# First expert stage of a two-block model on one Trainium2 core: the first turn written out ahead of the loop without a combine, the last turn written out behind it without a gather

## The chip, the cores and the metric

The kernel runs on one core of one Trainium2 chip. The metric is the time of one execution on the device, in microseconds (us). A core has five engines with programs of their own: TensorE (PE, matrix products into the eight banks of PSUM), VectorE (DVE), ScalarE (ACT), GpSimd (POOL) and SyncE (SP, which here issues transfers from HBM). They wait for each other by counting semaphores. Each engine has a sequencer that works through its program ahead of the units behind it.

## The reference, cut to what matters

The whole reference is two transformer blocks over 256 tokens of width 1024, all in float32. The first block ends in a hierarchical mixture of experts: a token picks one of 4 groups and in it 2 of 8 experts, so 2 of 32. This is the part that the change touches:

```python
def _hier_moe(h, rt_g, rt_g_b, rt_e, rt_e_b, ex_gate, ex_up, ex_down):
    ...
    wts = jax.nn.softmax(top_val, axis=-1) * p_top
    ...
    def expert_block(args):
        idx, w, e = args
        xb = tok_pad[idx]
        hb = jax.nn.silu(xb @ ex_gate[e]) * (xb @ ex_up[e])
        return (hb @ ex_down[e]) * w[:, None]
    ...
```

An expert maps its tokens from 1024 to 512 twice (gate and up), multiplies silu(gate) by up, and maps the result back to 1024 (down). The outputs are weighted and added up by token. The second block has latent attention, a dense feed-forward, a gated delta-rule layer and a second mixture of 8 experts; the change does not touch it.

## The kernel before, in words

The first expert stage is called "moe1" in the code. It handles the 32 experts in 16 turns of two. Where no expert has more than 64 tokens, which a branch on a value computed at run time decides (`moe_pe`, L2630, and its fellows), the stage gives each expert 64 places, so that the two experts of a turn fill the 128 partitions. Choosing and returning tokens is done with matrix products:

- `pick_dve` (L2375) compares ranks with places and makes two matrices of 256 tokens by 128 places: `pickG` of zeros and ones for the next turn (L2365 by way of `is_mine_dve`), and `pickW` with the weights of this turn (L2365, L2382).
- `gather_pe` (L2316) multiplies the tokens by `pickG`, 16 products at L2321 into banks 4 and 5. ScalarE copies the result to `xs` (`tokens_act`, L2348, at L2350).
- The gate products (first half) and up products (second half) run at L2406 into banks 6 and 7. ScalarE takes the silu (L2441), VectorE multiplies by up (L2456).
- PE turns the hidden values (L2414, four transposes) and `pickW` (L2418, two transposes). ScalarE copies the turned hidden values to `hid` (L2444), VectorE the turned `pickW` to `spread` (L2386).
- The down products run at L2427 into banks 4 and 5. VectorE copies them to `ys` (L2388).
- `combine_pe` (L2327) multiplies `ys` by `spread`, 8 products at L2332, and adds them to the sums of all tokens, which stay in banks 0 to 3 throughout the stage.

Each engine's program has one loop of 16 passes (L2397, L2437, L2450). PE's order in a pass is: gate and up of this turn, gather for the next turn, combine of the turn before, transposes, down. In the first pass `ys` and `spread` have been set to zero (L2370, L2371), so the combine adds zeros. In the last pass the gather collects tokens for a turn that does not exist. One more gather stands ahead of the loop and one more combine, which closes the sums, behind it.

The weights come in units of 2 MB, six to a turn, into six slots (`ex_sp`, L2138). SyncE issues the next turn's unit into a slot once the products that read the slot are counted: gates after the gate products, ups after the up products, downs after the down products. The loads of the following stage wait for the last down products of this one (`released`, L300, and L325). Behind the stage, PE takes a far branch past the other form of the stage (L2634), the sums go into the residual (L1997), and a normalization begins (L849).

The functions that the change touches, and what calls them:

Of the kernel before, what the change touches and what calls it, by code (L numbers as in the profile page):

```python
# [173 lines left out]
def along(ap, n):  # L174

    return ap.unsqueeze(len(ap.shape)).broadcast_to(list(ap.shape) + [n])


def over(ap, n, axis=1):

    shape = list(ap.shape)
    return ap.unsqueeze(axis).broadcast_to(shape[:axis] + [n] + shape[axis:])


def build(nc, A, out, const_at):

    ctx = ExitStack()
    S = Sems(nc, ctx)
# [36 lines left out]
    def const(name, parts=P):  # L225
        at, w = const_at[name]
        return consts[0:parts, at:at + w]
# [12 lines left out]
    pe, dve, act, pool, sp = nc.tensor, nc.vector, nc.scalar, nc.gpsimd, nc.sync  # L240
# [47 lines left out]
    def unit(u, k, n):  # L288

        return ring[slot(u)][:, 0:k * n].rearrange("p (k n) -> p k n", k=k)  # L290
# [36 lines left out]
    def arrived(u, i=0, eng=pe):  # L327

        eng.wait_ge(landed[slot(u)], i * 16 + 16 * loads_of_slot(u))
# [1677 lines left out]
    COUNT = {"moe1": N_EXP1, "ffn": 2, "moe2": N_EXP2}  # L2007
# [22 lines left out]
    pickG = slots.take(2, P)  # L2030
# [94 lines left out]
    def ptile(name, t, n):  # L2125

        return slice(t, n * P, n) if name == "moe1" else slice(t * P, (t + 1) * P)
# [188 lines left out]
    def gather_pe(name, at, also=None):  # L2316

        pe.wait_ge(S["pick_" + name], at)
        for k in range(KT):
            for tt in range(2):  # L2320
                ins = pe.matmul(PS[:, 4 + k // 4, (k % 4) * P:(k % 4 + 1) * P], htok[:, tt, k * P:(k + 1) * P],  # L2321
                                pickG[:, tt, :], start=tt == 0, stop=tt == 1)
                if tt == 0 and also is not None:
                    ins.then_inc(also, 1)
        ins.then_inc(S["gathered_" + name], 1)

    def combine_pe(name, at, closes=False):  # L2327

        pe.wait_ge(S["spread_" + name], at)
        pe.wait_ge(S["ys_" + name], at)  # L2330
        for m in range(KT):
            ins = pe.matmul(PS[:, m // 2, (m % 2) * N:(m % 2 + 1) * N], ys[:, m * P:(m + 1) * P], spread, start=False,  # L2332
                            stop=closes, skip_group_check=True)
            if closes and m % 2:
                ins.then_inc(S["experts"], 1)

    def as_they_lie_pe():
# [6 lines left out]
    def with_tokens_pe(name):  # L2344

        gather_pe(name, 1)

    def tokens_act(name, at):  # L2348
        act.wait_ge(S["gathered_" + name], at)
        act.activation(xs, PS[:, 4:6, :].rearrange("p b (k s) -> p (b k) s", s=P), ACT.Copy).then_inc(S["xs_" + name], 1)  # L2350
# [10 lines left out]
    def is_mine_dve(buf, e0, PG):  # L2361

        cap = P // PG
        slot = over(over(const("iota")[:, 0:cap], PG), 2)
        return dve.tensor_tensor(buf.rearrange("p t (m s) -> p t m s", s=cap), slot,  # L2365
                                 along(rank[:, :, bass.ds(e0, PG)], cap), ALU.is_equal)

    def first_pick_dve(name, PG):
        is_mine_dve(pickG, 0, PG).then_inc(S["pick_" + name], 1)
        dve.memset(ys, 0.0).then_inc(S["ys_" + name], 1)  # L2370
        dve.memset(spread, 0.0).then_inc(S["spread_" + name], 1)  # L2371
        if name in LAST_ADA:
            ada_group_dve(LAST_ADA[name])

    def pick_dve(name, at, e0, PG, next_PG):  # L2375

        w = pickW.rearrange("p t (m s) -> p t m s", s=P // PG)
        dve.wait_ge(S["gathered_" + name], at)
        is_mine_dve(pickG, e0 + PG, next_PG).then_inc(S["pick_" + name], 1)
        is_mine_dve(pickW, e0, PG).then_inc(S["pickw_" + name], 1)  # L2380
        dve.wait_ge(S["pickw_" + name], at * 2 - 1)
        dve.tensor_tensor(w, w, along(Wt[:, :, bass.ds(e0, PG)], P // PG), ALU.mult).then_inc(S["pickw_" + name], 1)  # L2382

    def outputs_dve(name, at, downs):
        dve.wait_ge(S["turned_" + name], at)
        dve.tensor_copy(spread, PS[:, 7, 0:N]).then_inc(S["spread_" + name], 1)  # L2386
        dve.wait_ge(S["weights_used"], downs)
        dve.tensor_copy(ys, PS[:, 4:6, :].rearrange("p b n -> p (b n)")).then_inc(S["ys_" + name], 1)  # L2388
# [3 lines left out]
    def ex_pairs_pe(name):  # L2392
        FT, cap = sum(SPLIT[name]), CAP[name]
        F = FT * P
        pair = [slice(m * cap, (m + 1) * cap) for m in range(2)]
        with_tokens_pe(name)
        with pe.Fori(0, COUNT[name] // 2) as i:  # L2397
            at = i + 1
            pe.wait_ge(S["xs_" + name], at)
            pe.wait_ge(S["spread_" + name], at)  # L2400
            for j in range(2):
                for m in range(2):
                    arrived(U[name] + 3 * m + j, i)
                for k in range(KT):
                    for m in range(2):
                        ins = pe.matmul(PS[pair[m], 6 + j, :], xs[:, k, pair[m]], unit(U[name] + 3 * m + j, KT, F)[:, k, :],  # L2406
                                        start=k == 0, stop=k == KT - 1)
                ins.then_inc(S["pair_" + name], 1)
            pe.wait_ge(S["ys_" + name], at)
            gather_pe(name, at + 1, S["gate_up"])  # L2410
            combine_pe(name, at)
            pe.wait_ge(S["hidden"], i * (2 * FT) + (ex_tiles[name] + 2 * FT))
            for f in range(FT):
                ins = pe.transpose(PS[:, 6, f * P:(f + 1) * P], htk[:, ptile(name, f, FT)], ident)  # L2414
            ins.then_inc(S["pair_turned_" + name], 1)
            pe.wait_ge(S["pickw_" + name], at * 2)
            for tt in range(2):
                ins = pe.transpose(PS[:, 7, tt * P:(tt + 1) * P], pickW[:, tt, :], ident)  # L2418
            ins.then_inc(S["turned_" + name], 1)
            pe.wait_ge(S["xs_" + name], at + 1)  # L2420
            pe.wait_ge(S["hid_" + name], at)
            for m in range(2):
                arrived(U[name] + 3 * m + 2, i)
            for f in range(FT):
                for j in range(2):
                    for m in range(2):
                        ins = pe.matmul(PS[pair[m], 4 + j, :], hid[:, f, pair[m]],  # L2427
                                        unit(U[name] + 3 * m + 2, FT, D)[:, f, j * 512:(j + 1) * 512], start=f == 0,
                                        stop=f == FT - 1)
                        if f == FT - 1 and j == 1:  # L2430
                            ins.then_inc(S["weights_used"], 1)
        combine_pe(name, COUNT[name] // 2 + 1, True)

    def ex_pairs_act(name):
        FT = sum(SPLIT[name])
        tokens_act(name, 1)
        with act.Fori(0, COUNT[name] // 2) as i:  # L2437
            act.wait_ge(S["pair_" + name], i * 2 + 1)
            for t in range(2 * FT):
                at = slice(t * C, (t + 1) * C)  # L2440
                act.activation(sil_pair[:, at], PS[:, 6, at], ACT.Silu).then_inc(S["silu"], 1)  # L2441
            tokens_act(name, i + 2)
            act.wait_ge(S["pair_turned_" + name], i + 1)
            act.activation(hid[:, 0:FT, 0:P], PS[:, 6, :].rearrange("p (f s) -> p f s", s=P), ACT.Copy)\  # L2444
               .then_inc(S["hid_" + name], 1)

    def ex_pairs_dve(name):
        FT = sum(SPLIT[name])
        first_pick_dve(name, 2)
        with dve.Fori(0, COUNT[name] // 2) as i:  # L2450
            pick_dve(name, i + 1, i * 2, 2, 2)
            dve.wait_ge(S["pair_" + name], i * 2 + 2)
            for t in range(2 * FT):
                at = slice(t * C, (t + 1) * C)
                dve.wait_ge(S["silu"], i * (2 * FT) + (ex_tiles[name] + t + 1))
                dve.tensor_tensor(htk[:, at], sil_pair[:, at], PS[:, 7, at], ALU.mult).then_inc(S["hidden"], 1)  # L2456
            outputs_dve(name, i + 1, i * 2 + (downs_before[name] + 2))

    FT2 = sum(SPLIT["moe2"])
    TILES2 = ex_tiles_of("moe2")  # L2460
# [29 lines left out]
    def narrow_hidden_pe(i, at, rounds):  # L2490
# [11 lines left out]
        for t, (t0, n) in enumerate(TILES2):  # L2502
            for b, what in enumerate(("gate", "up")):
# [13 lines left out]
                if t == 2 and b == 0:  # L2517
                    turn_tile(1)
        combine_pe("moe2", at)
        pe.wait_ge(S["hid_moe1"], i * 3 + (N_EXP1 // 2 + 2))  # L2520
        gather_pe("moe2", at + 1)
# [1454 lines left out]
```

## Time and profile before

| | us |
|---|---|
| runs, median of 3 | 2295.32 (2290.59 to 2296.18) |
| the profiled execution, its own time | 2285.66 |
| its span, first to last instruction | 2283.9 |
| PE busy in the span | 2088.2 (91%) |
| PE weight loads busy | 1446.8 (63%) |
| DVE busy | 777.0 (34%) |
| ACT busy | 423.2 (19%) |
| bytes moved | 512.06 MB, mean 224 GB/s |

The rows further down come from the one profiled execution. Times in them are us from the start of the span. A matmul's end is modelled, and PE overlaps one matmul with the next, so sums of single durations exceed the time taken; the chain of waits gives the pieces without overlap. A product of the kernel stands in the trace as two matmuls, each with its weight load. The first expert stage runs from about 644 us (its first gather) to about 1126 us (the last combine).

### The profile page before, as it was taken

How to read it: one execution, taken by the hardware profiler on the slowest of the kernel's cores; microseconds unless marked ns; L12 is line 12 of the kernel's file. 1: busy time of each engine (PE TensorE's matmuls, PEld its weight loads, DVE VectorE, ACT ScalarE, POOL GpSimd, SP SyncE). 2: the span in 40 equal slices, each digit the busy share in tenths (PEclk: the TensorE clock that was granted, in tenths of full speed). 3: DMA queues.
4: the chain of work that ended last, by engine and by line, in shares of the span. 5: the costliest groups of instructions: out<-in, count | busy, mean ns of one | idle time of the engine just before them, and what ended most of it. 6: DMA issues, size and time to landing. Idle time of an engine off the chain costs nothing.

```text
span 2283.9 us, 32229 instructions
## 1 busy us (share of the span) xinstructions
PE 2088.2 (91%) x13918; PEld 1446.8 (63%) x13918; DVE 777.0 (34%) x1632; ACT 423.2 (19%) x880; POOL 38.1 (2%) x34
## 2 busy tenths in 40 slices
PE   7999886887999999999899899999888889999998
PEld 4554664677744444444475688887677778648844
DVE  3494478456411111111233345315564320001001
ACT  2200244221311111111234300003412110000001
POOL 1000200000000000000000000000000000000000
PEclk9999987698989999999999999999997789999999
DMA  9610004203579999999666169743200077899696
GB/s 328 231 37 1 1 1 147 77 2 150 193 285 424 427 428 428 426 426 425 274 237 221 57 256 350 285 182 141 75 1 1 1 276 256 312 412 351 253 344 246
DMA packets 161957, 512.06 MB, mean 224 GB/s; under 512 B 9022, under 2 KB 32365, under 8 KB 149165
## 3 DMA queue, kind: packets, MB, share of 16 engines
q1 hardware_dynamic: 146352, 480.52, 53.9%
q10 hardware_dynamic: 15485, 29.77, 3.5%
q8 instruction: 96, 1.57, 0.3%
q14 instruction: 24, 0.20, 0.0%
HBM read 509.22 MB, written 1.05 MB: 223 GB/s over the span
## 4 chain that ended last, share of the span: by engine, by line
PE 84%; DVE 7%; ACT 4%; DMA 3%; issue 2%; SPq 0%; POOL 0%; ACTq 0%; DVEq 0%; POOLq 0%
PE PS L388 33%; PE PS L2406 10%; PE PS L2427 5%; PE PS L2560 4%; PE PS L2321 4%; PE PS L2332 4%; PE PS L2245 3%; DMA work<-in_moe_w_gate_up_dram 3%; PE PS L2511 2%; PE PS L2888 1%; PE PS L857 1%; PE PS L629 1%; PE PS L637 1%; PE PS L849 1%; PE PS L1668 1%
## 5 line engine op out<-in xcount | busy, mean ns | idle before, releaser
L388 PE MATMUL PS<-hT,work 128*128 128x256 f32 x1440 | 328.5, 389 | 4.5 <-ACT hT L919 4.0
L388 PEld LDWEIGHTS PS<-hT,work 128*128 128x128 f32 x1440 | 278.9, 195 | 49.7 <-issue 9.8
L388 PE MATMUL PS<-work 128*128 128x256 f32 (+2 forms) x768 | 239.4, 472 | 2.4 <-DVE work L1976 1.5
L2406 PE MATMUL PS<-work,sq 128*64 128x512 f32 x1024 | 222.6, 592 | 1.3 <-ACT sq L2350 1.3
L388 PEld LDWEIGHTS PS<-work 128*128 128x128 f32 (+1 forms) x768 | 147.8, 193 | 91.6 <-issue 74.8
L388 PE MATMUL PS<-sq,work 128*128 128x128 f32 x1408 | 162.2, 279 | 12.0 <-DMA work<-in_moe_w_gate_up_dram 12.0
L388 PEld LDWEIGHTS PS<-sq,work 128*128 128x128 f32 x1408 | 161.8, 196 | 14.0 <-DMA work<-in_moe_w_gate_up_dram 13.0
L2406 PEld LDWEIGHTS PS<-work,sq 128*64 128x64 f32 x1024 | 76.2, 137 | 144.4 <-issue 144.4
L2427 PE MATMUL PS<-work 128*64 128x512 f32 x512 | 113.4, 595 | 12.0 <-ACT work L2444 12.0
L2560 PE MATMUL PS<-work 128*64 128x512 f32 (+1 forms) x352 | 114.4, 593 | 2.0 <-ACT work L2590 2.0
L2388 DVE COPY work<-PS 128x1024 f32<-128x1024 f32 x22 | 26.9, 1224 | 232.4 <-PE PS L2427 119.1
L2321 PEld LDWEIGHTS PS<-work,xc 128*128 128x128 f32 x768 | 87.8, 192 | 14.3 <-issue 13.5
L2321 PE MATMUL PS<-work,xc 128*128 128x128 f32 x768 | 91.4, 277 | 0.0
L2332 PE MATMUL PS<-work 128*128 128x256 f32 x384 | 87.2, 380 | 2.9 <-DVE work L2388 2.9
L2560 PEld LDWEIGHTS PS<-work 128*64 128x64 f32 (+1 forms) x352 | 46.1, 163 | 66.2 <-issue 66.2
L2427 PEld LDWEIGHTS PS<-work 128*64 128x64 f32 x512 | 36.6, 137 | 78.5 <-issue 78.5
L2511 PE MATMUL PS<-work,sq 128*64 128x512 f32 (+1 forms) x384 | 76.9, 558 | 5.8 <-issue 3.4
L2456 DVE TENSOR_TENSOR work<-work,PS 128x64 f32<-128x64 f32 x128 | 18.2, 215 | 184.2 <-PE PS L2406 184.2
L2332 PEld LDWEIGHTS PS<-work 128*128 128x128 f32 x384 | 71.1, 190 | 14.5 <-issue 5.8
L2245 PE MATMUL PS<-work 128*128 128x256 f32 x352 | 76.3, 379 | 0.0
L2245 PEld LDWEIGHTS PS<-work 128*128 128x128 f32 x352 | 66.9, 190 | 9.1
L1997 DVE SCALAR_TENSOR_TENSOR xT<-PS,mod,xT 128x256 f32<-128x256 f32 x48 | 21.6, 481 | 128.5 <-PE PS L388 91.2
(588 smaller groups left out, 2329.2 us busy)
## 6 DMA issues: line engine op xcount, KB each, us to landing
work<-in_ex_gate_dram SPq DMA_DIRECT2D x32, 2048.0 KB, 12.2
work<-in_ex_up_dram SPq DMA_DIRECT2D x32, 2048.0 KB, 15.2
work<-in_ex_down_dram SPq DMA_DIRECT2D x32, 2048.0 KB, 10.8
work<-in_moe_w_gate_up_dram SPq DMA_DIRECT2D x32, 2048.0 KB, 10.4
work<-in_moe_w_down_dram SPq DMA_DIRECT2D x16, 2048.0 KB, 13.8
work<-in_ada_w_dram ACTq DMA_DIRECT2D x14, 2048.0 KB, 11.4
work<-in_moe_w_gate_up_dram SPq DMA_DIRECT2D x16, 1536.0 KB, 13.2
work<-in_ada_w_dram SPq DMA_DIRECT2D x10, 2048.0 KB, 11.8
```

What stands on the lines that cost most here:

```text
L388: ins = pe.matmul(outp, lhs, rhs, start=n == 0, stop=n == len(pairs) - 1, **kw)
L629: ins = pe.matmul(ada_rows_at(n)[0][32 * j:32 * j + 32, :], cond[:, 4 * q + j, :], w[:, 4 * q + j, :], start=q == 0, stop=q == 1)
L637: ins = pe.matmul(o, ada_rows_at(n)[1][:, m * P:(m + 1) * P], const("sel")[:, v:v + nv], start=True, stop=True)
L849: ins = pe.matmul(PS[:, banks[0], 0:N], ones, src[:, k, :], start=k == 0, stop=k == kt - 1)
L2245: ins = pe.matmul(PS[:, m // 2, (m % 2) * N:(m % 2 + 1) * N], wd[:, t, m * P:(m + 1) * P], hidden_of(k, t0 + t), start=opens and m % 2 == ...
L2321: ins = pe.matmul(PS[:, 4 + k // 4, (k % 4) * P:(k % 4 + 1) * P], htok[:, tt, k * P:(k + 1) * P], pickG[:, tt, :], start=tt == 0, stop=tt ...
L2332: ins = pe.matmul(PS[:, m // 2, (m % 2) * N:(m % 2 + 1) * N], ys[:, m * P:(m + 1) * P], spread, start=False, stop=closes, skip_group_check ...
L2388: dve.tensor_copy(ys, PS[:, 4:6, :].rearrange("p b n -> p (b n)")).then_inc(S["ys_" + name], 1)
L2406: ins = pe.matmul(PS[pair[m], 6 + j, :], xs[:, k, pair[m]], unit(U[name] + 3 * m + j, KT, F)[:, k, :], start=k == 0, stop=k == KT - 1)
L2427: ins = pe.matmul(PS[pair[m], 4 + j, :], hid[:, f, pair[m]], unit(U[name] + 3 * m + 2, FT, D)[:, f, j * 512:(j + 1) * 512], start=f == 0, ...
L2511: ins = pe.matmul(PS[pair2[m], 6 + b, 0:n * P], xs[:, k, pair2[m]], unit(us[m], KT, n * P)[:, k, :], start=k == 0, stop=k == KT - 1)
L2560: ins = pe.matmul(PS[mine, 4 + b, :], hid[:, f, mine], unit(u, n, D)[:, f - t0, b * 512:(b + 1) * 512], start=f == 0, stop=f == FT2 - 1)
```

## The change

The body of the loop becomes a function `turn` on PE, ScalarE and VectorE. PE calls it once ahead of the loop for turn 0 with `first=True`, which leaves the combine out, in a loop for turns 1 to 14, and once behind the loop for turn 15 with `closing=True`. The closing turn has no gather, no wait for the copy of its tokens, and its combine counts one up on the semaphore `gate_up` for each of 8 products, which the gather did otherwise. ScalarE runs a loop of 15 passes and then the closing turn without the copy of tokens. VectorE runs a loop of 15 passes and then the closing turn without the pick for a next turn. SyncE is as before.

```diff
-    def combine_pe(name, at, closes=False):
+    def combine_pe(name, at, closes=False, also=None):
...
-            if closes and m % 2:
+            if also is not None:
+                ins.then_inc(also, 1)
+            elif closes and m % 2:
                 ins.then_inc(S["experts"], 1)
...
-        is_mine_dve(pickG, e0 + PG, next_PG).then_inc(S["pick_" + name], 1)
+        if next_PG:
+            is_mine_dve(pickG, e0 + PG, next_PG).then_inc(S["pick_" + name], 1)
...
-        with_tokens_pe(name)
-        with pe.Fori(0, COUNT[name] // 2) as i:
+        last = COUNT[name] // 2 - 1
+
+        def turn(i, first=False, closing=False):
             at = i + 1
...
-            gather_pe(name, at + 1, S["gate_up"])
-            combine_pe(name, at)
+            if not closing:
+                gather_pe(name, at + 1, S["gate_up"])
+            if not first:
+                combine_pe(name, at, also=S["gate_up"] if closing else None)
...
-            pe.wait_ge(S["xs_" + name], at + 1)
+            if not closing:
+                pe.wait_ge(S["xs_" + name], at + 1)
...
-        combine_pe(name, COUNT[name] // 2 + 1, True)
+
+        with_tokens_pe(name)
+        turn(0, first=True)
+        with pe.Fori(1, last) as i:
+            turn(i)
+        turn(last, closing=True)
+        combine_pe(name, last + 2, True)
...
-            tokens_act(name, i + 2)
+            if not closing:
+                tokens_act(name, i + 2)
...
+        tokens_act(name, 1)
+        with act.Fori(0, last) as i:
+            turn(i)
+        turn(last, closing=True)
...
-        with dve.Fori(0, COUNT[name] // 2) as i:
-            pick_dve(name, i + 1, i * 2, 2, 2)
+        last = COUNT[name] // 2 - 1
+
+        def turn(i, next_PG):
+            pick_dve(name, i + 1, i * 2, 2, next_PG)
...
+        with dve.Fori(0, last) as i:
+            turn(i, 2)
+        turn(last, 0)
```

## Rows read from the trace of the kernel before

**Rows 1.** The page, part 4: the chain that ended last, by engine and line.
```profile
PE 84%; DVE 7%; ACT 4%; DMA 3%; issue 2%; SPq 0%; POOL 0%; ACTq 0%; DVEq 0%; POOLq 0%
PE PS L388 33%; PE PS L2406 10%; PE PS L2427 5%; PE PS L2560 4%; PE PS L2321 4%; PE PS L2332 4%; PE PS L2245 3%; DMA work<-in_moe_w_gate_up_dram 3%; PE PS L2511 2%; PE PS L2888 1%; PE PS L857 1%; PE PS L629 1%; PE PS L637 1%; PE PS L849 1%; PE PS L1668 1%
```

**Rows 2.** The chain from 640 to 720 (first turn): start, length, what.
```profile
662.72 3.77 PE PS L2321 x32
666.49 3.46 PE PS L2332 x16
669.94 0.48 PE PS L2414 x4
...
670.45 0.61 ACT work L2444
671.05 0.33 issue
671.38 7.09 PE PS L2427 x32
678.47 13.73 PE PS L2406 x64
```

**Rows 3.** The chain from 1085 to 1180 (last turn).
```profile
1091.19 13.73 PE PS L2406 x64
1104.93 3.77 PE PS L2321 x32
1108.69 3.46 PE PS L2332 x16
...
1113.59 7.13 PE PS L2427 x32
```

**Rows 4.** Timeline of ScalarE, first turn: start, length, what [idle before <-releaser].
```profile
666.52 1.02 ACT L2350 ACTIVATE sq<-PS 128x1024 f32<-128x1024 f32 x1 [9.59 <-PE PS L2321]
```

**Rows 5.** Timelines of ScalarE and VectorE in the last turn.
```profile
1098.10 1.04 ACT L2441 ACTIVATE work<-PS 128x64 f32<-128x64 f32 x8 [13.03 <-PE PS L2406]
...
1105.07 1.14 DVE L2456 TENSOR_TENSOR work<-work,PS 128x64 f32<-128x64 f32 x8 [11.35 <-PE PS L2406]
```

**Rows 6.** Windows: engines' busy us, then PE clock, DMA share, GB/s.
```profile
676.00:678.00 2.00, 2.00 (x12) 0.73 (x10) 0.00 (x0) 0.00 (x0) 0.00 (x0) 1.00 0.65 279
678.00:680.00 2.00, 2.00 (x12) 0.61 (x10) 1.46 (x2) 0.00 (x0) 0.00 (x0) 1.00 0.63 115
680.00:682.00 2.00, 2.00 (x12) 0.75 (x10) 0.86 (x3) 0.00 (x0) 0.00 (x0) 1.00 0.69 279
693.20:722.68 29.48, 28.73 (x152) 14.38 (x152) 3.88 (x15) 3.94 (x11) 0.00 (x0) 1.00 1.00 426
```

**Rows 7.** Two pairs of loads and their landings: ups at 928.1, downs at 1091.2.
```profile
L2160 SPq DMA_DIRECT2D work<-in_ex_up_dram x2: 332/357/382, 928.1 to 928.5; - x2
...
DMA to landing us min/median/max: 15.3/17.6/19.8
...
L2160 SPq DMA_DIRECT2D work<-in_ex_down_dram x2: 332/338/343, 1091.2 to 1091.7; - x2
...
DMA to landing us min/median/max: 9.4/11.6/13.8
```

**Rows 8.** Branches (ns min/median/max), PE behind the stage, packets from 700 to 1060.
```profile
L2397 PEldq COMPARE_BRANCH  x16: 76/208/247, 674.1 to 1116.3; - x16
...
L2634 PEldq COMPARE_BRANCH  x2: 3427/4765/6103, 1122.2 to 2266.8; - x2
...
1128.35 3.72 PE L849 MATMUL PS<-xT,consts 128*128 128x256 f32 x16 [2.54 <-issue]
...
DMA packets 10542, 153.51 MB, mean 426 GB/s; under 512 B 1173, under 2 KB 1173, under 8 KB 1173
...
q1 hardware_dynamic: 10542, 153.51, 100.6%
```

**Rows 9.** Timeline of SyncE: the first load behind the stage.
```profile
1120.73 1.01 SPq L325 DMA_DIRECT2D work<-in_ada_w_dram  x2
```

More of the change, by code:

```diff
@@ L2431, in ex_pairs_pe, with turn @@
                             ins.then_inc(S["weights_used"], 1)
-        combine_pe(name, COUNT[name] // 2 + 1, True)
+        with_tokens_pe(name)
[4 more added lines that the diff above has]
+        combine_pe(name, last + 2, True)
     def ex_pairs_act(name):
         FT = sum(SPLIT[name])
-        tokens_act(name, 1)
-        with act.Fori(0, COUNT[name] // 2) as i:
+        last = COUNT[name] // 2 - 1
+        def turn(i, closing=False):
             act.wait_ge(S["pair_" + name], i * 2 + 1)
@@ L2449, in ex_pairs_dve @@
         first_pick_dve(name, 2)
-        with dve.Fori(0, COUNT[name] // 2) as i:
-            pick_dve(name, i + 1, i * 2, 2, 2)
+        last = COUNT[name] // 2 - 1
+        def turn(i, next_PG):
+            pick_dve(name, i + 1, i * 2, 2, next_PG)
             dve.wait_ge(S["pair_" + name], i * 2 + 2)
```

## The prediction

> **What bounds the kernel now.** I read the chain of waits first: it says which engine ends the span. TensorE (PE) holds 84% of it [rows 1], and the changed stage, the first expert stage, appears there as L2406, L2427, L2321 and L2332. Next I read the chain inside that stage, in its first turn [rows 2] and its last [rows 3], since only those two change. The reader is to see one pattern: gate and up products (13.7 us), the gather for the next turn (3.77), the combine of the turn before (3.46), transposes (0.48), a copy on ScalarE (0.61), 0.33 without a cause shown, down products (7.09). From 678.47 to the next 707.95 a turn takes 29.48 us, and no transfer stands between its pieces. ScalarE and VectorE wait for PE nearly all the time: 13.03 us ahead of the silu, 11.35 ahead of the product with up [rows 5]. So what leaves PE's stream here leaves the stage, if two things don't come in between: ScalarE's copies, and the expert weights, which move at 426 GB/s with the load queues busy all the time [rows 6]. Last I read the landings of the weights [rows 7] and the branches [rows 8].
>
> **First turn: the combine goes.** It multiplies zeros there. Taken out of PE: 8 products, in the trace 16 matmuls, 3.46 us from 666.49 to 669.94 [rows 2]. Not all of that is gained, because the copy of the gathered tokens then stands in the way. Before, ScalarE began it at 666.52 and needed 1.02 us [rows 4], and the combine covered it. Now the transposes follow the gather at once and end at 666.49 + 0.48 = 666.97, while ScalarE is busy to 667.54. Its next copy, the hidden one, starts at about 667.56, ends 0.61 later at 668.17, and the down products start 0.33 after that, at 668.50 instead of 671.38: 2.88 us earlier. Bounds: 3.46 if the two copies didn't collide; 2.5 if the loop's start, now between this turn and the next, shows as one more 0.33 gap. I take 2.88, since the copy has a row. The loop's own instructions are register work that PE's sequencer does ahead of time: the first turn's branch took at most 247 ns at 674.1 [rows 8], while the matmuls ended at 678.47. That lead of 4 us hides them; without it they would cost about the branch's 0.2 us, once.
>
> **Do the weights follow?** PE 2.88 us ahead releases every later buffer 2.88 us earlier, but the loads may not come earlier. In the first turn the queue ran dry: 279, 115 and 279 GB/s in the three stretches from 676 to 682, against 426 in a full turn [rows 6]. That is (147 + 311 + 147)/426 x 2 us = 2.84 us of unused load time just ahead of the down weights that PE releases at 678.5. These are now issued at 675.6, so the loads can move by nearly the whole 2.88. And if they did not move at all? The tightest up weights in the rows were issued at 928.5 and landed 19.8 us later, at 948.3 [rows 7]. Their turn starts at 678.47 + 9 x 29.48 = 943.79 and wants them half of 13.73 later, at 950.66; 2.88 earlier is 947.78, so a wait of 0.5 us. The loss from this side is between 0 and 0.5 us; I take 0.
>
> **Last turn: the gather goes, and with it one copy on ScalarE and one pick on VectorE.** On PE that is 16 products, 32 matmuls, 3.77 us (1104.93 to 1108.69) [rows 3]. Its result was never used, but PE waited for its copy. Now the combine runs from 1104.93 to 1108.39. What is late next? The transposes want the hidden values, which VectorE had at 1105.07 + 1.14 = 1106.21 [rows 5]: 2.2 us of slack. ScalarE is idle, so the hidden copy ends at 1108.39 + 0.48 + 0.02 + 0.61 = 1109.50 and the down products start at 1109.83 instead of 1113.59: 3.76 us. They want the last down weights, issued at 1091.7 and landed 13.8 us later, at 1105.4 [rows 7]. With the 2.88 us of the first turn PE wants them at 1106.95: 1.5 us of slack even if the loads come no earlier. I take 3.76, which is also the upper end; the lower one, if these weights took as long as the slowest in rows 7 (19.8 us, to 1111.5), leaves 2.1 us of both gains together.
>
> **Edits at no cost.** The pick on VectorE and the copy (1.02 us on ScalarE [rows 4]) leave engines that wait. A table load on ScalarE may come or go with the written-out turn; it would lie in the wait of 13 us ahead of the silu [rows 5], and without that cover cost its own length, once. The gather's eight counts on one semaphore now come from the last combine's eight products, so its total stays 128, and its next reader is in a much later stage. No wait is added. SyncE's program is the same: behind the stage it waits for the last down products, and the next stage's first loads were issued at 1120.73, when these had ended [rows 9]. They move with PE, and so does what waits for them.
>
> **Sum.** 2.88 + 3.76 = 6.64 us. The profiled execution took 2285.66 (span 2283.9): it becomes 2279.0. The median of the runs, 2295.32, lies 9.66 above the profiled one, 0.4%, which alters a gain of 6.6 by 0.03 at most: 2295.32 - 6.64 = 2288.68.
>
> **Rivals.**
> *The loop no longer returns for free (slower).* The back edge of the loop (L2397) took 76 to 247 ns and no instruction was loaded while it ran: all 10542 packets from 700 to 1060 belong to the weights [rows 8]. A far branch (L2634), which leaves this stage and a later one, took 3427 and 6103 ns, part of it beside a combine, and behind this stage PE idled 2.54 us without a releaser. One written-out turn now stands ahead of the loop, so the loop lies elsewhere in the instruction stream. If its start had to be loaded again at each return, the 14 passes left have 13 returns: 13 x 2.54 = 33.0 us, less 6.64: 26.4 us slower, 2321.7. It outweighs the gain from 0.51 us per return on. Against it: a turn has 152 matmuls and 152 weight loads [rows 6] before as after, and that loop paid nothing. Chance 0.05.
> The Trainium skill, Runtime: NRT & Kernel Launch (Instruction fetch mechanics), speaks for this rival: instructions come in blocks of 256, prefetched in sequence, and a taken branch whose target is outside a window of two blocks stalls. By its window a loop of 304 and more instructions could fit or not, by where it starts, and the sum would be the rival's; the same section gives PE a memory of 2048 instructions, by which the loop always fits and the sum stays mine. The trace agrees with the stall at the far branch (3427 and 6103 ns) and shows none at the old loop's 15 returns.
> *The written-out last turn comes late.* At the loop's end PE enters code that it has not run, while the weights fill the queues. One stall of the far branch's size, 2.54 us, leaves 4.1: 2291.2. For: that stall happened under the same traffic. Against: behind the old loop the combine's matmuls ran on with no such gap, and this code follows in sequence, without a jump. Chance 0.10.
> *The loads end the stage.* If jitter takes the 2.4 us by which the tightest up weights were early (950.66 - 948.3), PE waits and the first turn's gain is eaten: 3.76 left, 2291.6. For: 426 GB/s at full queues. Against: the bound of 0.5 us above. Chance 0.08.
> *The change does less than it says.* A later wait might take back all of it: 2295.3. Only loads with a fixed date could do that, and the next ones are issued on PE's own progress [rows 9]. Chance 0.05.
>
> **How the numbers follow.** My forecast has 0.72. Its gain is 0.29%, beside the 0.3% (6.9 us) that a measurement of this kernel can tell from no change, so the spread of the runs decides: they lie from 2290.59 to 2296.18, the median near the top; from their mean, 2294.0, I would come to 2287.4. I give 0.42 to beyond 0.3% and 0.30 to within. The exit and load rivals (0.18) add 0.03 faster, 0.13 same, 0.02 slower; the fourth 0.03 same, 0.02 slower; the loop 0.05 slower. Together 0.45, 0.46, 0.09. The range takes the forecast with some 5.5 us below for the spread, and reaches up over the middle rivals to no gain: 2283 to 2295.
>
> **What would show it.** Right: the first turn's down products start about 20 us after its gate products (22.6 before), with the two ScalarE copies back to back; turns of 29.48 us with no wait for a load; in the last turn a combine right behind the up products and 18.6 us to the down products (22.4 before); the end of the stage 6.6 us earlier and the rest of the span as long as before. Wrong: a PE wait on the up or down weights, a gap where the loop returns or ends, or branch times of microseconds in turns 2 to 15.

## The result, and the profile after

The changed kernel takes 2279.12 us (median of 20 runs, 2270.06 to 2289.44). The kernel before, now run 20 times as well, takes 2286.68 us (2282.97 to 2297.83). The ratio is 0.9965 with a 95% interval from 0.9952 to 0.9979: a gain of 0.35%, some 8 us. The gain was forecast as 6.64 us, close to this. The time that was forecast, 2288.7, was 9.6 us too long, and its range of 2283 to 2295 missed by 3.9 us: 8.6 of the 9.6 us lie in the time from which the gain was taken off. One later execution of another version, at 2533.79 us and a granted clock of 0.811, was in a slow state and enters none of the figures below.

The profiled execution of the changed kernel took 2288.96 us, span 2287.1, which is *longer* than the profiled one of before (2283.9). So the two traces must be compared piece by piece, not by their ends.

The first turn, in the chain of waits of the changed kernel (start, length, what; L2410 is now the line of gate and up, L2434 that of down, L2352 the copy of the gathered tokens), beside [rows 2]:

```profile
654.76 13.95 PE PS L2410 x64
668.72 3.78 PE PS L2321 x32
...
672.52 1.03 ACT sq L2352
673.56 0.58 issue
674.13 7.09 PE PS L2434 x32
681.22 13.73 PE PS L2410 x64
694.95 3.77 PE PS L2321 x32
698.72 3.46 PE PS L2332 x16
```

The combine is gone, and the copy of the tokens now stands in the chain, as forecast. Down starts 19.37 us after the gate products, 22.62 before: 3.25 us gained. The next turn, which has a combine again at 698.72, is as it was.

The last turn, same view, beside [rows 3]:

```profile
1093.94 13.73 PE PS L2410 x64
1107.68 3.65 PE PS L2332 x16
1111.33 0.48 PE PS L2420 x4
...
1111.84 0.61 ACT work L2459
1112.44 0.04 issue
1112.48 7.14 PE PS L2434 x32
```

No gather, a combine right behind the up products, and down 18.54 us after the gate products instead of 22.40: 3.86 us gained. Ahead of down stands 0.04 us where the loop has 0.33.

ScalarE in the first turn, beside [rows 4]:

```profile
672.52 1.02 ACT L2352 ACTIVATE sq<-PS 128x1024 f32<-128x1024 f32 x1 [9.59 <-PE PS L2321]
673.44 0.59 ACT L2459 ACTIVATE work<-PS 128x512 f32<-128x512 f32 x1
```

The two copies stand back to back. The second starts 0.10 us before the first ends in the trace.

Did the loads follow? The windows of the changed kernel at the place where the queue ran dry before, beside [rows 6] (the last three columns are PE's granted clock, as a share of its full 2.4 GHz, the busy share of the DMA engines, and GB/s):

```profile
678.00:680.00 2.00, 2.00 (x12) 0.86 (x10) 0.00 (x0) 0.00 (x0) 0.00 (x0) 1.00 1.05 451
680.00:682.00 2.00, 2.00 (x12) 0.81 (x10) 0.73 (x1) 0.00 (x0) 0.00 (x0) 1.00 0.94 401
682.00:684.00 2.00, 2.00 (x12) 0.75 (x10) 1.58 (x4) 0.00 (x0) 0.00 (x0) 1.00 1.03 434
```

Before it was 279, 115 and 279 GB/s: the gap in the load stream has closed. The last down weights landed in time, beside [rows 7]: issued by 1094.4 and landed at most 14.9 us later, so by 1109.3, against 1112.48.

```profile
L2160 SPq DMA_DIRECT2D work<-in_ex_down_dram x2: 333/376/420, 1094.0 to 1094.4; - x2
...
DMA to landing us min/median/max: 10.5/12.7/14.9
```

The loop's returns and the far branch of the changed kernel by their lines (ns min/median/max), and then the timeline of PE behind the stage, beside [rows 8]:

```profile
L2442 PEldq COMPARE_BRANCH  x14: 76/208/241, 706.4 to 1089.6; - x14
...
L2660 PEldq COMPARE_BRANCH  x2: 3632/5600/7567, 1121.2 to 2269.8; - x2
```

```profile
1128.81 6.37 PE L849 MATMUL PS<-xT,consts 128*128 128x256 f32 x16 [4.10 <-issue]
```

The loop returns as cheaply as before. But behind the stage PE idled 4.10 us instead of 2.54, and the 16 matmuls of the normalization at L849 took 6.37 us instead of 3.72. The windows around it say at which clock:

```profile
1124.00:1128.80 4.80, 0.71 (x4) 0.28 (x2) 1.62 (x4) 0.00 (x0) 0.00 (x0) 0.85 1.05 384
1128.80:1134.00 5.20, 5.19 (x12) 4.16 (x13) 0.00 (x0) 0.00 (x0) 0.00 (x0) 0.50 1.05 406
```

After the idle stretch PE was granted half its speed (1.2 of 2.4 GHz), while the kernel before had 1.00 in the same place. That is 1.6 + 2.6 us, over half of the stage's gain, given back in this one trace.

In pieces of the two traces: the stage, from its first gate products to the first residual (L1997, which adds the stage's sums back), 474.57 us before (648.76 to 1123.33) and 467.48 after (654.76 to 1122.24), 7.09 gained; from there to the first products of the next stage 29.42 and 33.71, 4.29 lost; the rest 1131.15 in both; and 6.0 us were lost ahead of the stage, where nothing had been changed. So the open question was not the gain but the losses around it: does the change cause them? Each run below is given with its ratio to the kernel before, and the 95% interval.

### The profile page after: what moved, and what is told of

Read it like the earlier page. It is cut to its first block, busy times and chain, and to the rows that moved or that the text cites. A ratio compares the mean times of both kernels' runs of the same rounds, so it can differ in the third digit from the quotient of the medians.

```text
span 2287.1 us, 32093 instructions
## 1 busy us (share of the span) xinstructions
PE 2089.5 (91%) x13870; PEld 1446.9 (63%) x13870; DVE 776.7 (34%) x1631; ACT 421.1 (18%) x878; POOL 38.4 (2%) x34
## 4 chain that ended last, share of the span: by engine, by line
PE 83%; DVE 7%; ACT 4%; DMA 4%; issue 2%; SPq 0%; POOL 0%; ACTq 0%; DVEq 0%; POOLq 0%
PE PS L388 33%; PE PS L2410 10%; PE PS L2434 5%; PE PS L2586 4%; PE PS L2321 4%; PE PS L2332 3%; PE PS L2245 3%; DMA work<-in_moe_w_gate_up_dram 3%; PE PS L2537 2%; PE PS L2914 1%; PE PS L857 1%; PE PS L629 1%; PE PS L849 1%; PE PS L637 1%; DMA hT<-in_w_ada_dram 1%
## 5 line engine op out<-in xcount | busy, mean ns | idle before, releaser
L2410 PE MATMUL PS<-work,sq 128*64 128x512 f32 x1024 | 222.6, 592 | 1.1 <-ACT sq L2352 1.1
L2410 PEld LDWEIGHTS PS<-work,sq 128*64 128x64 f32 x1024 | 76.6, 137 | 143.7 <-issue 142.4
L2434 PE MATMUL PS<-work 128*64 128x512 f32 x512 | 113.4, 595 | 11.9 <-ACT work L2459 10.9
L2434 PEld LDWEIGHTS PS<-work 128*64 128x64 f32 x512 | 36.8, 137 | 78.1 <-issue 76.3
L2332 PEld LDWEIGHTS PS<-work 128*128 128x128 f32 x368 | 68.1, 190 | 14.9 <-issue 6.6
L1997 DVE SCALAR_TENSOR_TENSOR xT<-PS,mod,xT 128x256 f32<-128x256 f32 x48 | 21.9, 481 | 127.9 <-PE PS L388 91.2
```

Source lines behind the costliest of these rows:

```text
L2434: ins = pe.matmul(PS[pair[m], 4 + j, :], hid[:, f, pair[m]], unit(U[name] + 3 * m + 2, FT, D)[:, f, j * 512:(j + 1) * 512], start=f == 0, ...
```

## The experiments

**The same kernel again.** Theory A is that the far branch costs more since the code moved, theory B that gap and clock belong to that execution.

> The changed kernel once more, unaltered, for a second trace. Theory A (the far branch behind the stage costs more since the change): from the first gate products to the first residual 467.5 us again (474.6 before), then again a gap of about 4.1 us ahead of L849 and its 16 matmuls at half clock, 6.4 us instead of 3.7; the time then is about 3 us below the kernel before (ratio 0.9987). Theory B (that gap and clock are an accident of one execution): 467.5 us again, the gap about 2.5 us and L849 in 3.7 us; the time is about 7 us below (ratio 0.997).

Ratio 0.9966 (0.9947 to 0.9985). The profiled execution took 2272.76 us, 16.2 less than the first of the same program. Windows of the first trace, then of this one: ahead of the stage, the stage, behind it up to the next products, the rest.

```profile
0.00:649.92 649.92, 557.70 (x4607) 393.34 (x4608) 362.65 (x716) 162.23 (x284) 38.37 (x34) 0.87 0.30 111
654.76:1122.24 467.48, 454.16 (x2358) 225.40 (x2359) 61.14 (x207) 61.93 (x175) 0.00 (x0) 1.00 0.96 405
1122.24:1155.95 33.71, 24.40 (x108) 16.96 (x107) 14.13 (x30) 12.66 (x33) 0.00 (x0) 0.80 0.96 372
1155.95:2287.10 1131.15, 1049.49 (x6770) 807.69 (x6769) 338.01 (x678) 183.21 (x386) 0.00 (x0) 0.95 0.57 210
```

```profile
0.00:640.95 640.95, 547.88 (x4606) 386.59 (x4607) 362.60 (x716) 162.31 (x284) 38.18 (x34) 0.88 0.30 113
645.80:1113.33 467.53, 454.14 (x2358) 225.17 (x2359) 61.05 (x207) 61.91 (x175) 0.00 (x0) 1.00 0.96 405
1113.33:1141.89 28.56, 21.00 (x109) 14.61 (x107) 14.14 (x30) 12.66 (x33) 0.00 (x0) 0.94 1.05 411
1141.89:2271.00 1129.11, 1047.03 (x6770) 806.28 (x6769) 337.84 (x678) 183.21 (x386) 0.00 (x0) 0.96 0.57 212
```

The stage is the same within 0.05 us, at full clock. All else differs: 9.0 us ahead, 5.2 behind, 2.0 in the rest, each with a lower clock in the slower execution. Behind the stage the gap was 2.36 us and L849 at full speed, as before the change. Theory A falls: the same code gave the short gap. B is what this trace shows.

**One half of the change at a time.** First the first turn alone:

```diff
-        with pe.Fori(1, last) as i:
+        with pe.Fori(1, last + 1) as i:
             turn(i)
-        turn(last, closing=True)
```

with the loops of ScalarE and VectorE back at 16 passes.

> Only the first turn is written out without its combine; the last stays in the loop with its gather. If the two gains add up: 474.6 - 3.25 = 471.3 us from the first gate products to the first residual, first turn 26.5 us, last 29.5; time about 3 us less (ratio 0.9986). Theory A: the gap ahead of L849 differs from the 2.5 us of before, since the code behind the far branch lies elsewhere. Theory B: it is 2.5 us or scatters without pattern.

Then the last turn alone:

```diff
-        turn(0, first=True)
-        with pe.Fori(1, last) as i:
+        with pe.Fori(0, last) as i:
             turn(i)
         turn(last, closing=True)
```

> Only the last turn is written out without gather and copy; the first stays in the loop with its combine. If the two gains add up: 474.6 - 3.86 = 470.7 us from the first gate products to the first residual; time about 4 us less (ratio 0.9983). The down products of the last turn start 0.04 us behind the hidden copy, as in the changed kernel, not 0.33 as in the loop, if that 0.33 is the loop's waits on computed counts. Theory A and B as for the first turn alone.

From the first gate products to the first residual the first half took 471.39 us and the second 470.81: 3.18 and 3.76 less than 474.57, together 6.94 of the 7.04 to 7.09 of both. Their ratios are 0.9979 (0.9963 to 0.9994) and 0.9989 (0.9967 to 1.001); the second alone can't be told from nothing by time, only by its trace. In the last turn of the second, 0.04 us stand ahead of down; in that of the first, which is still in the loop, 0.33. L849 began after gaps of 2.44 and 2.34 us, in the first with part of its matmuls at half speed (5.41 us for the 16), while the gap of 2.54 us in the trace of before left them at full speed: the length of the gap alone does not decide the clock.

**The far branch moved ahead of the stage.** In `moe_pe`, the form that does not run is put first:

```diff
+        with pe.If(ok == 0):
+            weight_rows_pe(name)
+            ex_pe(name)
         with pe.If(ok == 1):
             ex_pairs_pe(name) if name == "moe1" else ex_ranked_pe()
-        with pe.If(ok == 0):
-            weight_rows_pe(name)
-            ex_pe(name)
```

> The changed kernel, with PE's other form of the two expert stages placed ahead of the one that runs, so that the far branch is taken ahead of the stage and none behind it. Theory A: the gap ahead of L849 goes and L849 runs at full clock; from the first residual to the products of the next stage (33.9 us in the changed kernel, 29.6 before) about 27 us; ahead of the stage the branch shows as some us in which PE still has the zero products of L2185 to do, so at most 2 us come back there; time 9 to 11 us below the kernel before (ratio 0.9955). Theory B: as the changed kernel, about 7 us below (0.997).

Ratio 0.9974 (0.9955 to 0.9994), where 0.9955 was expected. The gap ahead of L849 is gone, and from the first residual to the next products it took 25.93 us. But ahead of the stage PE now waits for the first gather, as its timeline and the branch's line show:

```profile
644.61 5.11 PE L2185 MATMUL PS<-consts 128*128 128x512 f32 x8
652.63 3.83 PE L2321 MATMUL PS<-work,xc 128*128 128x128 f32 x32 [2.92 <-issue]
```

```profile
L2658 PEldq COMPARE_BRANCH  x2: 5943/6258/6572, 645.9 to 1843.0; - x2
```

The branch needs a value that comes late, begins at 645.9, takes 6.6 us, and L2185 covers only part of that. I had expected at most 2 us; it was 2.92, about what the other end had saved (28.56 - 25.93 = 2.63 us, against the second trace of the changed kernel). The gap is the far branch: it went where the branch went. `moe_pe` serves the second expert stage as well, so the edit moved that branch too; there the first gather waited 5.51 us, and the rest of the span took 1133.7 us, against 1131.2 and 1129.1 in the two traces of the changed kernel.

**All of PE's turns written out.** This tests where the 0.29 us per turn come from that the written-out turns don't have, and whether the loads set the turn.

```diff
-        with pe.Fori(1, last) as i:
+        for i in range(1, last):
             turn(i)
```

> The changed kernel with PE's turns 1 to 14 written out as well (the loops of the other engines stay). Theory C (the 0.33 us ahead of the down products, 0.04 to 0.10 in the written-out turns, are PE's waits on counts computed in the loop): turns of 29.48 - 0.28 = 29.20 us, the stage shorter by 14 x 0.28 = 3.9 us than the changed kernel (463.6 us from the first gate products to the first residual), if the loads follow: they then need 431 GB/s instead of 427; time about 10.5 us below the kernel before at the same clock. Theory D (the loads set 29.48): turns stay between 29.4 and 29.5 and PE waits for up weights; time as the changed kernel. Should instruction loading hurt written-out turns, PE idles within them and turns get longer than 29.48.

Ratio 0.9955 (0.9937 to 0.9972), median 2273.95. Thirteen of the 14 turns take 29.25 us instead of 29.48, one 29.58; the stage takes 464.54 us. In the chain of a middle turn, from its combine on:

```profile
720.42 3.46 PE PS L2332 x16
723.88 0.47 PE PS L2420 x4
724.34 0.22 PE PS L2424 x2
724.56 0.51 issue
725.08 7.09 PE PS L2434 x32
```

From the end of the four transposes (724.34) to down it is 0.74 us, and 0.96 in the loop. So writing the turns out saves 0.23 us a turn (0.28 expected), at the place that theory C names. The instructions there have changed as it says: at the line of the waits for loads (L329), PE's sequencer ran 82 ALU_OP and 16 FUSED_REGOPS in the changed kernel and 26 and 2 here, 4 and 1 fewer in each of the 14 turns. That these account for the whole 0.23 us is argued, not shown. The loads nearly set the pace at this point, and so D is near too. The turn of 29.58 has a wait inside its gate and up products in the chain, at the very time when its up weights landed (issued at 951.1, 21.9 us, so at 973.0):

```profile
966.14 6.87 PE PS L2410 x32
973.00 0.11 issue
973.11 7.09 PE PS L2410 x32
```

```profile
L2160 SPq DMA_DIRECT2D work<-in_ex_up_dram x2: 333/356/380, 950.7 to 951.1; - x2
...
DMA to landing us min/median/max: 16.0/19.0/21.9
```

**The kernel before again.**

> The kernel before, unaltered, for a second trace. If the 8 to 16 us by which executions of one kernel differ come from stages ahead of and behind the first expert stage, where PE works at either clock: from the first gate products to the first residual 474.6 us again, within 0.1, while the start of the stage and the length of what follows move by several us with the granted clock. If they come from inside the stage: another length there.

Ratio 1.0002 (0.9987 to 1.0017). The profiled execution had a span of 2288.3 us: 474.69 us in the stage and 29.44 behind it, as in the first trace, and 4.4 us more than there ahead of it. The rest took 1131.0 us (1131.1 there): at 0.938 and 0.940 the two executions differ only ahead of the stage, where the expectation had what follows move as well.

**The last combine behind the far branch.** The branch is then reached while the down products run:

```diff
-        combine_pe(name, last + 2, True)
...
         with pe.If(ok == 0):
             weight_rows_pe(name)
             ex_pe(name)
+        if name == "moe1":
+            with pe.If(ok == 1):
+                combine_pe(name, COUNT[name] // 2 + 1, True)
```

> The changed kernel with PE's last combine moved behind the other form of the stage, so that the far branch is reached while the last down products still run. Theory E (the gap of 2.3 to 4.1 us ahead of L849 is the loading of the branch's target, about 6 us from the branch to the first instruction behind it): the branch starts some 4 us before the down products end, its 6 us lie beside them and beside the copy on VectorE (1.4 us of waiting), so the combine starts at most 0.5 us later than before and the gap ahead of L849 goes; from the first residual to the products of the next stage about 26 us instead of 28.6; no price at the start of the stage, unlike the run with the forms exchanged; about 9 us below the kernel before at the same clock (ratio 0.996). Rival (PE's units have to run empty before a far branch is followed): the gap moves ahead of the combine, some 2 us, and the time stays as in the changed kernel (0.997).

Ratio 0.9948 (0.9926 to 0.9971). The timeline of PE from the down products on, and the branch's line:

```profile
1110.48 7.09 PE L2434 MATMUL PS<-work 128*64 128x512 f32 x32 [0.47 <-ACT work L2458]
1119.02 3.69 PE L2332 MATMUL PS<-work 128*128 128x256 f32 x16 [1.44 <-DVE work L2391]
1122.54 3.62 PE L849 MATMUL PS<-xT,consts 128*128 128x256 f32 x16
```

```profile
L2659 PEldq COMPARE_BRANCH  x2: 3337/3487/3637, 1113.1 to 2260.8; - x2
```

The combine waits for VectorE no longer than before (1.44 us) and L849 follows without a gap. The branch begins at 1113.1 and ends before the down products do (1117.57). The rival, a gap ahead of the combine, falls. Behind the stage the branch took 5.89 to 7.57 us in seven traces (two of before, two of the changed kernel, both halves, all turns written out), and in each L849 began within 0.1 us of its end. What E says of loading has support: within each of these branches, and within the one here, a 16 KB packet moved on the instruction queue q8 (two in the one of 7.57 us), while in the kernel before and in the changed kernel none moved from 700 to 1060, with the loop running. The branch is also shorter here, 3.34 us and not the 6 us expected. From 1113.1 to 1116.4 no weights move, whereas behind the stage they move at 367 to 378 GB/s in the seven traces; that this is the reason is not shown. From the residual on it takes 26.64 us (28.56 and 33.71 in the two traces of the changed kernel), and nothing is paid at the start.

**Both of the last two.**

> PE's turns all written out and the last combine behind the far branch: both edits together. If they add up: from the first gate products to the first residual 464.5 us, at most 0.5 more, then 26 us to the products of the next stage; 12 to 15 us below the kernel before at the same clock (ratio 0.994). If one takes the place of the other: 464.5 us and 28 to 30 us behind it, time as with all turns written out alone (0.9955).

The pieces add up: 464.20 us in the stage and 25.71 behind it, together 14.1 us less than the 474.57 + 29.42 of the kernel before. Ratio 0.9956 (0.9938 to 0.9974), median 2277.29. By time it beats the kernel before, but its ratio alone does not tell it from the change or from the other versions that go beyond it: their intervals overlap, since executions of one kernel differ by more.

**What the executions differ by.** Each comes with its mean granted clock. I fitted time = level of the kernel minus slope times clock to 172 executions (71 of before, 32 of the changed kernel, 7 to 12 of the others, 6 with all turns written out). The slope is 1.55 us per 0.001, the scatter about the line 2.0 us, where the runs of before and of the changed kernel spread over 20 and 19 us, at clocks from 0.933 to 0.946. Levels against the kernel before, at one clock:

| kernel | us, 95% |
|---|---|
| before again | -1.0 ± 1.5 |
| the change | -6.9 ± 0.8 |
| first turn alone | -4.2 ± 1.2 |
| last turn alone | -4.1 ± 1.2 |
| far branch ahead of the stage | -7.4 ± 1.2 |
| combine behind the branch | -10.8 ± 1.6 |
| all turns written out | -13.2 ± 1.7 |
| both | -14.4 ± 1.2 |

The clock is given to 0.001, and a kernel could alter it, so these figures are a reading aid beside the ratios. They go with the pieces of the traces for the change and its halves (7.1, 3.2, 3.8) and for both of the last edits (14.1). For all turns written out the stage gives 10.0 us and the level 13.2, from 6 executions; the 3.2 us between them are not explained.

## Why the prediction was right or wrong, point by point

- *The base (wrong; this step took the time out of the range).* The prediction took 6.64 off 2295.32, the median of three runs. It noted that the profiled execution had taken 2285.66, but asked of the 9.66 us between them what they do to the gain, not which of the two is the usual time, though it noted that the median stood near the top of its three. Twenty runs, these three among them, have their median at 2286.68; the three rank 2nd, 3rd and 7th from the top. The range allowed 5.5 us below the forecast for "the spread", read from three runs that spanned 5.6 us; 20 runs span 14.9. The prediction's other figure, 2279.0 from the profiled execution, is what was measured, in part by luck: that execution lay 1.0 us below the median of 20, and the gain came out 0.9 us larger than forecast. Why the three came out high stays open, since their clocks are not on record; by the fit, 2295.3 is where this kernel comes out at a mean clock of 0.935.
- *First turn, 2.88 us: right in its mechanism, too small.* 3.25 in the first trace, 3.18 in the run with this half alone. The copy of the tokens does take the combine's place in the chain. The copies overlap by 0.10 us, and the 0.33 ahead of down shrinks to 0.10 as well, as in the turns written out later. The bound of 3.46 held.
- *The loads follow: right.* 451, 401 and 434 GB/s where there was a gap, and turns of 29.48 us with no wait for a load.
- *Last turn, 3.76 us: right, 3.86 measured (3.76 alone).* Two terms that the sum did not have nearly cancel: the combine lost 0.19 us (3.65 instead of 3.46) and the gap ahead of down gave 0.28.
- *Sum, 6.64 us: 7.09 in the stage by trace, 7.56 by the medians, about 8 by the ratio.* Its place beside the 0.3% was right; one outcome can't test the chances.
- *The rest of the span as long as before: wrong in the first trace (from the residual on 4.3 us longer), nearly right in the second (2.9 us shorter).* Clock and gap differ between executions; that the change alters them is shown by no trace, and the repeat and the halves speak against it.
- *The loop no longer returns for free: did not happen.* 14 branches of 76 to 241 ns.
- *The written-out last turn comes late: did not happen.* No gap between the loop's last down products, which end at 1093.94, and the closing turn, which starts there.
- *The loads end the stage: not here.* It begins to happen 0.23 us per turn further on: with all turns written out one turn of 14 waits.
- *The far branch.* The prediction used it only as a price for a rival. It is a cost in itself, 2.3 to 4.1 us of idle PE behind the stage, at times with half clock after it, and moving one combine hides it. The Trainium skill, Runtime: NRT & Kernel Launch (Instruction fetch mechanics), has a taken branch to code outside the window stall for a load of instructions while sequential code is prefetched. The runs agree on both: the branch took 3.3 to 7.6 us with an instruction packet in it, and 16 written-out turns ran in a row without a gap of that size, while 15 such packets moved from 700 to 1060.

## What to carry to other kernels

Take a forecast off the profiled execution, or off many runs, and when the two disagree by more than the gain, widen the range by that difference until it is explained. A change of a few microseconds is judged in the trace of its own stage, where two executions agreed within 0.05 us (0.12 for the kernel before), while their ends differed by 16. The first and last pass of a software pipeline do work for a pass that does not exist; writing them out pays that work back, less what the engine behind it then shows (here ScalarE's copy of the tokens, once the combine no longer covers it).

## What the runs showed of the hardware that was not expected

- Of one program, two executions differed by 16.2 us, at mean granted clocks of 0.936 and 0.944, in stretches where PE often waits; a stretch of 467.5 us in which it hardly waits (granted 1.00) repeated within 0.05 us.
- After an idle stretch of 4.10 us PE ran 16 matmuls at half clock in 6.37 us instead of 3.72; after two of 2.33 and 2.44 us part of them, after others from 2.34 to 2.54 us none.
- Behind the stage a taken far branch lasted 5.9 to 7.6 us while weights moved at 367 to 378 GB/s, and 3.34 and 3.37 us with no weights in flight; reached 4 us before the down products ended, it left no gap.
- Between ScalarE's hidden copy and the down products lay 0.32 to 0.33 us in the loop and 0.04 to 0.10 in turns written out, where PE's sequencer has fewer register instructions.
